# Latent attention's software pipeline: transposes, normalising and scaling one unit later

### What does this kernel compute?

```python
def block(args):
    i, qn_b, qr_b = args
    s = (jnp.einsum('nqhd,nshd->nhqs', qn_b, k_nope)
         + jnp.einsum('nqhr,nsr->nhqs', qr_b, k_rope)).astype(jnp.float32) * MLA_SCALE
    qpos = i * Q_BLOCK + jnp.arange(Q_BLOCK)
    s = jnp.where(kpos[None, :] <= qpos[:, None], s, NEG)
    p = jax.nn.softmax(s, axis=-1).astype(v.dtype)
    return jnp.einsum('nhqs,nshd->nqhd', p, v)
```

### What was edited?

On all three engines the steps behind the exponential move to a later place in the lists. TensorE: both transposes of unit u-2 now stand in unit u, where the first one stood in unit u-1 (after its own second scores), and the first pair's values stand in unit 6, between its two scores, where they stood in unit 5 behind both. ScalarE: the scaling of unit u-1 stands between the two exponentials of unit u, where that of unit u stood at the end of unit u. VectorE: unit u-1 is normalised in the place where unit u was. At the end of a group four transposes and copies are left where three were. No operation is added or taken away.

```diff
@@ attention_tensor
                     for u in range(2 * HG):
                         scores(U + u, 0)
+                        if u == 6:
+                            values(2 * g)
+                        if u >= 2:
+                            turned(U + u - 2, 0)
+                        scores(U + u, 1)
                         if u >= 2:
                             turned(U + u - 2, 1)
-                        scores(U + u, 1)
-                        if u == 5:
-                            values(2 * g)
-                        if u:
-                            turned(U + u - 1, 0)
                         for f in extra[g].get(u, ()):
                             f()
-                    for i, (q, c) in enumerate(((6, 1), (7, 0), (7, 1))):
+                    for i, (q, c) in enumerate(((6, 0), (6, 1), (7, 0), (7, 1))):
                         if g + 1 < NG:
                             keys(g + 1, i)
                         turned(U + q, c)
-                    if g + 1 < NG:
-                        keys(g + 1, 3)
                     values(2 * g + 1)
@@ attention_scalar
                     for u in range(2 * HG):
+                        exponential(U + u, 0)
                         for f in ahead[g].get(u, ()):
                             f()
-                        exponential(U + u, 0)
+                        if u >= 2:
+                            turned_out(U + u - 2, 0)
+                        if u:
+                            scaled(U + u - 1)
+                        exponential(U + u, 1)
                         if u >= 2:
                             turned_out(U + u - 2, 1)
-                        exponential(U + u, 1)
-                        if u:
-                            turned_out(U + u - 1, 0)
-                        scaled(U + u)
-                        if u == 5:
+                        if u == 6:
                             pair_out(2 * g)
-                    for i, (q, c) in enumerate(((6, 1), (7, 0), (7, 1))):
+                    for i, (q, c) in enumerate(((6, 0), (6, 1), (7, 0), (7, 1))):
                         if g + 1 < NG:
                             keys(g + 1, i)
                         turned_out(U + q, c)
-                        if g + 1 == NG and i < 2:
-                            parts.high_half(act, s_out0 + 1, i)
-                    if g + 1 < NG:
-                        keys(g + 1, 3)
+                        if i == 0:
+                            scaled(U + 7)
+                        if g + 1 == NG and i in (1, 2):
+                            parts.high_half(act, s_out0 + 1, i - 1)
                     pair_out(2 * g + 1)
@@ attention_vector
                         maximum(U + u, 1)
                         for f in between[3 * u + 1]:
                             f()
-                        normalise(U + u)
+                        if u:
+                            normalise(U + u - 1)
                         for f in between[3 * u + 2]:
                             f()
+                    normalise(U + 7)
                     for fs in between[24:27]:
```

### What did one profiled run look like?

How to read it: one execution, slowest core, us unless ns; L and a number is a source line. 1 busy time by engine, 2 the same in 40 slices (tenths; PEclk the granted TensorE clock), 3 DMA queues, 4 the chain that set the end, 5 groups by cost and what they waited for, 6 DMA issues and landing times. The chain is left out here.

```text
span 949.9 us, 15423 instructions; the slowest of 8 cores (928.1 to 949.9 us)
## 1 busy us (share of the span) xinstructions
PE 847.2 (89%) x6161; PEld 698.5 (74%) x6161; DVE 533.3 (56%) x1184; ACT 424.3 (45%) x824; POOL 257.9 (27%) x180
## 2 busy tenths in 40 slices
PE   3999999778997797687867999999999999999995
PEld 3988876444564453344536999999999878999995
DVE  3544686468728758813361569999744265444401
ACT  4658137634534455346651465555443134322201
POOL 0268510055504100031011645555655100000000
PEclk9999997767786897899878899999999999999998
DMA  8554561022202200143205654444455599587660
GB/s 239 151 145 95 161 177 25 0 66 69 66 23 79 76 3 1 46 136 132 100 1 147 201 178 174 179 180 164 133 179 184 161 314 291 184 293 264 204 216 23
DMA packets 41520, 129.58 MB, mean 136 GB/s; under 512 B 7268, under 2 KB 21572, under 8 KB 34440
## 3 DMA queue, kind: packets, MB, share of 16 engines
q1 hardware_dynamic: 35560, 110.75, 37.3%
q0 software_dynamic: 5888, 17.83, 6.3%
HBM read 126.96 MB, written 1.09 MB: 135 GB/s over the span
## 5 line engine op out<-in xcount | busy, mean ns | idle before, releaser
L212 POOL TENSOR_TENSOR sb_trunk_weights_lo<-sb_stream_raw,sb_trunk_weights_hi 128x1024 fp32r<-128x1024 f32 (+2 forms) x46 | 115.5, 2512 | 113.9 <-ACT sb_trunk_weights_hi L196 57.0
L196 ACT CAST sb_trunk_weights_hi<-sb_stream_raw 128x2048 fp32r<-128x2048 f32 (+2 forms) x44 | 72.8, 1655 | 71.7 <-PE ps_bank L223 56.6
L357 POOL DMA_INDIRECT sb_stream_raw<-cache_T,sb_page_rows x64 | 68.8, 1074 | 128.5 <-PE ps_bank L1411 114.4
L223 PE MATMUL ps_bank<-sb_trunk_h_lo,sb_trunk_weights_hi 128*128 128x262 f32 x352 | 100.6, 286 | 0.0
L221 PE MATMUL ps_bank<-sb_trunk_h_hi,sb_trunk_weights_lo 128*128 128x262 f32 x352 | 100.4, 285 | 0.0
L222 PE MATMUL ps_bank<-sb_trunk_h_hi,sb_trunk_weights_hi 128*128 128x262 f32 x352 | 100.2, 285 | 0.0
L1931 DVE TENSOR_REDUCE sb_chunk_max<-ps_bank 128x1 f32<-128x512 f32 x64 | 42.0, 656 | 100.6 <-PE ps_bank L1528 97.3
L1528 PE MATMUL ps_bank<-sb_s_powers,sb_queries 97*128 97x512 f32 (+1 forms) x128 | 77.5, 703 | 0.5 <-ACT sb_u_tokens L1671 0.5
L212 DVE TENSOR_TENSOR sb_trunk_weights_lo<-sb_stream_raw,sb_trunk_weights_hi 128x1024 fp32r<-128x1024 f32 (+2 forms) x46 | 52.5, 1141 | 44.1 <-ACT sb_trunk_weights_hi L196 39.8
L1539 PEld LDWEIGHTS ps_bank<-sb_ident,sb_turn_area 128*128 128x128 f32 x176 | 22.8, 161 | 60.9 <-issue 58.4
L221 PEld LDWEIGHTS ps_bank<-sb_trunk_h_hi,sb_trunk_weights_lo 128*128 128x128 f32 x352 | 66.7, 189 | 0.1
(11 more groups left out here) (477 smaller groups left out, 2204.0 us busy)
## 6 DMA issues: line engine op xcount, KB each, us to landing
sb_stream_raw<-f_w_gu SPq DMA_DIRECT2D x28, 1024.0 KB, 4.9
sb_stream_more<-f_w_gu SPq DMA_DIRECT2D x16, 1024.0 KB, 5.6
sb_stream_raw<-f_w_down SPq DMA_DIRECT2D x22, 704.0 KB, 4.5
sb_stream_more<-f_w_down SPq DMA_DIRECT2D x10, 704.0 KB, 5.3
sb_stream_raw<-e_w_out SPq DMA_DIRECT2D x8, 768.0 KB, 6.3
sb_stream_raw<-o_w_in SPq DMA_DIRECT2D x6, 1024.0 KB, 7.9
sb_w_out_swa<-o_w_out SPq DMA_DIRECT2D x8, 512.0 KB, 12.5
sb_x_chunk<-x SPq DMA_DIRECT2D x6, 512.0 KB, 9.6
```

The lines of the kernel that those rows point to most:

```text
L196: self.nc.scalar.copy(self.hi[:, n % self.RING, 0:width], self.stream.raw[:, n % SLOTS, 0:width]).then_inc(self.hi_done, 1)
L212: where.tensor_tensor(self.lo[n % self.RING][:, cols], self.stream.raw[:, n % SLOTS, cols], self.hi[:, n % self.RING, cols].bitcast(F32), ...
L223: return self.nc.tensor.matmul(out, hi, x_lo, start=False, stop=stop)
L357: nc.gpsimd.indirect_dma_start(out=ck[:, n % PR, :], out_offset=None, in_=A["cache_T"], in_offset=bass.IndirectOffsetOnAxis(ap=idx[:, n:n ...
```

### What were the times without the change?

| what | value |
|---|---|
| median of 3 executions | 948.24 us (947.97 to 976.56) |
| profiled execution, its own time | 951.69 us |
| its span | 949.9 us |
| busy in the span: TensorE, VectorE, ScalarE, GpSimd | 89%, 56%, 45%, 27% |
| first group and second, 195 to 255, 255 to 345 us: VectorE busy | 46.23 of 60 us, 60.08 of 90 us |
| third group, 345 to 433 us: VectorE busy | 47.20 of 88 us |
| fourth group, 433 to 497 us: VectorE, ScalarE busy | 31.13, 39.73 of 64 us |
| one exponential of 512 (line 1709), one scaling (line 1714) | 688 ns, 723 ns |
| one maximum of 512 (line 1931) | 690 ns |

### Did it help?

Change in run time: +3.7%.

The kernel after takes 983.32 us (median) against 948.11 us; the ratio is 1.0367, with a 95% interval of 1.0285 to 1.0449. It is slower, by about 35 us, where 9 us were forecast. Both numbers are those of the slowest of eight cores, and single executions scatter by some us; a few disturbed ones (up to 1022 us) are left out of the ratio. The profiled execution took 978.17 us.

The account below looks back on a forecast made before the run. The prediction took VectorE to fill the loop in the first three head groups. Its terms, -12 (removed wait), +2 (steady units), +13 (values) and +6 (group ends), summed to +9, so 957 us, range 936 to 973.

Parts of the forecast that it names:

- The credit of 12 us: Normalising's wait for ScalarE's exponential, 19.9 us over all attention: put a unit later it goes, at most -20 us, counted -12.
- the chain beside it: Second maximum to second maximum, the second exponential queued behind the previous unit's scaling: 7.3 us, no shorter than today's unit.
- steady units keep their length: Steady units of the attention loop: they gain little from the change, +2 us in all.
- The values at +13 us: First pair's value products, after the change holding back unit 6's second scores: +4 us in each of four groups, counted +13.
- VectorE runs dry for some 5 us in each group: VectorE behind the first pair's value products: idle some 5 us after the change, against 0.99 us lost before.
- The group ends at +6 us: End of each group: four transposes and copies instead of three, one scaling among them, +1.5 us four times, +6.

### Why was the prediction wrong?

The direction was right and the size was not: 957 us forecast, with 936 to 973 as range, 983.32 us measured.

**The main cause.** The transposes of a unit and their copies now come later. In the attention of the median core, from its first maximum to its last, the whole change costs 26.7 us (284.5 to 311.2 us). With only the transposes, their copies and the first values late, it costs 17.0 us (to 301.5 us); scaling and normalising a unit later as well, which were to pay for this, bring it to 307.8 us (6.3 more), and ScalarE's side work behind the first exponential to 311.2 us (3.4 more). The mean spans of the eight cores give the same order of steps with +14.9, +5.3 and +5.8 us. The slowest core's time with the transposes late alone, 977.36 against 949.84 us, says too much: in its profile the slowest core came 11 us or more later than the others to its first maximum, ahead of the changed code.

The late transposes alone cost in three places. The ends of the first three groups get a fourth round of keys and transposes (1.9, 2.0 and 3.2 us longer). The first pair's values stand ahead of transposes that free one of four exponential buffers, so exponentials wait for transposes (22.2 us on its slowest core, no such wait before). And the two units with much side work of ScalarE take 8.5 and 8.4 us instead of 6.5 and 5.9.

**The terms that failed.** Two were far off. A later scaling and normalising were credited with 12 us and gave 3.5. ScalarE's side work, which the diff moves behind the first exponential, stood at nothing, and the two units with it grew by 9.0 us. The group ends, counted at 6 us, cost 10.2.

**The credit of 12 us was mis-sized.** The wait of the normalising for the exponential did go, from 19.9 to 1.8 us. But only unit 0 of the groups became shorter, by 0.5, 1.3, 1.6 and 0.1 us, together 3.5 us, and the units without values or side work lengthened by 0.7 in all. In the place of that wait, the maxima wait longer for the scores and their mask (99.1 us before, 130.1 after, on the slowest core of each; other losses are in this too). The upper bound of a removed wait was taken at 60%, though the chain beside it, reckoned at 7.3 us per unit, already said that the units could not become shorter.

**That steady units keep their length was right.** Units 1 to 4, save the two with side work, stayed within 0.5 us.

**The values at +13 us came near with a wrong base.** Units 5 and 6 together grew by 1.3, 0.8, 3.4 and 3.7 us, 9.2 in all. The forecast read from the third group that VectorE lost only 0.99 us behind the values before. In the other three groups of the same core it ran dry for 2.8 to 5.3 us there:

```profile
241.98 0.69 DVE L1931 TENSOR_REDUCE sb_chunk_max<-ps_bank 128x1 f32<-128x512 f32 x1 [3.12 <-PE ps_bank L1528]
...
323.52 0.69 DVE L1931 TENSOR_REDUCE sb_chunk_max<-ps_bank 128x1 f32<-128x512 f32 x1 [2.83 <-PE ps_bank L1528]
...
480.95 0.69 DVE L1931 TENSOR_REDUCE sb_chunk_max<-ps_bank 128x1 f32<-128x512 f32 x1 [5.28 <-PE ps_bank L1528]
```

Not all of this is due to the values: with seven eighths of them left out of the kernel before, units 5 and 6 became 2.6 and 2.2 us shorter in the first and last group and 0.5 us longer in the two between. After the change unit 5, which lost the values, is 6.4 us shorter in the mean of the cores, summed over the four groups, and unit 6, which got them, 15.4 us longer. The forecast gave little for the first; that it still came within 4 us of the 9.2 was in part luck. With the same products left out of both kernels, the distance in attention fell by 7 us.

It was forecast that VectorE runs dry for some 5 us in each group. After the change it was 2.65 us in the first group, 2.67, 3.67 and 4.67 us in the others. In the first group the values took 3.4 us (243.06 to 246.45), where the 5.8 us of the forecast were read in the third group before. The granted clock is the reason for that difference: over these products it was 1.00 here, and 0.50 there for the first 4.6 of the 5.8 us (2.4 and 1.2 GHz), and a product of the same shape took 0.38 and 0.63 us.

**The group ends at +6 us were too small.** The three ends ahead of a next group grew by 4.4, 3.8 and 2.0 us, 10.2 in all. One round more was priced about right (1.9 and 2.0 us in the first two groups with the transposes late alone, for 1.5 forecast). What was left out is that the last exponential of a group stands behind a scaling, which waits for a normalising, which stands behind a scan pair: 3.35 us from the last maximum to the first transposes became 5.08 us.

**One term was missing.** The diff also swaps the first exponential with ScalarE's side work (the sample token's exponential, the gates). The side work stood ahead of that exponential; now it stands between it and a copy that TensorE waits for. The two units grew by 4.3 and 4.7 us. Putting the side work first again gave 1.4 and 2.2 us of that back; 4.5 us of the 9.0 are there with the transposes late alone. In the gates' unit a table load lies in that place, in the kernel after:

```profile
478.43 0.19 ACT L1707 ACTIVATION_READ_ACCUMULATOR sb_turn_area<-ps_bank,sb_chunk_neg_max 128x1 f32 x1
478.64 1.28 ACT L1737 ACT_TABLE_LOAD   x1
479.93 1.22 ACT L1737 ACTIVATE sb_s_work<-ps_bank,sb_b_glu 128x262 f32<-128x262 f32 x3
481.03 0.60 ACT L1722 COPY sb_probs_T_b<-ps_bank 128x512 f32<-128x512 f32 x1
...
481.77 0.87 PE L1539 MATMUL ps_bank<-sb_ident,sb_turn_area 128*128 128x128 f32 x3 [3.73 <-ACT sb_probs_T_b L1722]
```

TensorE waits 3.73 us for the copy; 1.28 us of it are the load. The Trainium skill, "ScalarE: Activation LUTs", section "What ACT_TABLE_LOAD costs", has 1283 ns for the load and about 1380 ns of draining on top. The first agrees with this row; the second doesn't show here, since the next activation starts 0.01 us after the load ends and the load 0.02 us after the instruction before it.

**Summed by rows**: -2.8 for the units without values or side work, +9.2 for the values, +10.2 for the ends, +9.0 for the side work make +25.6, beside the 26.7 us of the median core's attention. The mean of the spans grew by 26.0 us, of which 24.0 lie in the attention. The medians of the slowest core differ by 35 us, 9 more. Part of that is in the choice of executions: in the mean over the eight cores and over the executions that the ratios count, the spans are 937.1 us (six of the kernel before, run beside the experiments) and 968.5 us (three of the kernel after), 31 us apart. The rest stays open: the stretch from the last maximum to the first product of the feed-forward layer varied from 49.9 to 59.8 us between cores before and from 55.0 to 65.6 after. ScalarE's longest wait in it, for the transfer of the output weights, doesn't tell the two apart (15.0 us on the slowest core before, 16.2 us after), and no run was made on it.

### What carries over to other kernels?

In this kernel a deeper pipeline paid only in the units whose bound was the wait that it removes (unit 0 of each group, 3.5 us of a wait of 19.9); look at what stands next in line behind that wait, and count the wait at nothing if another chain through the unit is as long. Its price is due at every end of a group, where one round more stands (1.9 to 3.2 us here), and wherever a long item of one in-order list now stands ahead of something that frees a shared bank or buffer. When code moves in one list, check each neighbour that it passes: side work of ScalarE cost 3.6 us more in two units when it stood one place later, between an exponential and a copy that TensorE needs. And read a cost in every group, not in one: behind the values VectorE ran dry for 0.99 us in the group that was read and for 2.8 to 5.3 us in the other three.

### What was not expected of the hardware?

Nothing in the hardware's behaviour itself surprised, but one thing in how the lists lock into each other did. Delaying scaling and normalising alone cost 66 us (1015.44 against 949.84 us), and delaying the transposes too brought it back to 35 us over before: one engine's instruction that comes 4.08 us early in its list (TensorE's transposes before the scaling was done) holds all later scores with it, and units of 6.4 to 7.4 us became units of 10.1 to 11.5 us. Such stretches are slow in a second way: the same four transposes took 1.11 us where TensorE had waited 4.08 us before them (granted clock 0.50, 1.2 GHz) and 0.63 us at the end of the first group of the kernel with the whole change (granted clock 1.00, 2.4 GHz), and the mean granted clock of the cores with the late scaling alone was 0.896 to 0.917, where it had been 0.917 to 0.943 before.
